# The last five output tiles of the mixer behind the up pairs one to five, one each, with the doubled weight requests behind them

### What does this kernel compute?

```python
def layer(x, ...):                                   # four of them, one after the other
    z = rmsnorm(x, g_pre_mix) @ w_in
    ya, yb = pooling(z), short_conv(z)               # group A, group B
    mix = concat(head_rmsnorm(ya), head_rmsnorm(yb)) @ w_out    # "output tiles": 17 tiles of 128 rows
    x = x + rmsnorm(mix, g_post_mix)                 # "post", "residual"
    h = rmsnorm(x, g_pre_ffn)                        # "pre"
    g, v = causal_dwconv3(h @ w_up)                  # 22 "up pairs": 128 columns of g and of v
    f = (silu(g) * v) @ w_down
    x = x + rmsnorm(f, g_post_ffn)
```

### Which lines change?

Output tiles 12 to 16 are multiplied after up pairs 1, 2, 3, 4, 5 instead of 1, 3, 5, 7, 9. Their post norms come in loops 2 to 6 (before: 2, 4, 6, 8, 10) and their pre norms in loops 3 to 7 (before: 3, 5, 7, 9, 11). The four weight units of the output product count as read after 6 pairs instead of 10, which changes the order in which slots are given out, and the loops that request two units are 8 to 15 instead of 5, 7, 9 and 11 to 15.

```diff
-UP_STEPS = {1: 12, 3: 13, 5: 14, 7: 15, 9: 16}
-O_FREED = 10
-UP_TWO = (5, 7, 9, 11, 12, 13, 14, 15)
-UP_POSTS = {0: (11,), 2: (12,), 4: (13,), 6: (14,), 8: (15,), 10: (16,)}
-UP_NORMS = {0: (10,), 1: (11,), 3: (12,), 5: (13,), 7: (14,), 9: (15,), 11: (16,)}
+UP_STEPS = {1: 12, 2: 13, 3: 14, 4: 15, 5: 16}
+O_FREED = 6
+UP_TWO = (8, 9, 10, 11, 12, 13, 14, 15)
+UP_POSTS = {0: (11,), 2: (12,), 3: (13,), 4: (14,), 5: (15,), 6: (16,)}
+UP_NORMS = {0: (10,), 1: (11,), 3: (12,), 4: (13,), 5: (14,), 6: (15,), 7: (16,)}
```

### What did one profiled run look like?

The page is one execution under the profiler, slowest core; times in us unless marked ns, Lnnn a source line. Parts: engine busy times, 40 slices in busy tenths (PEclk is TensorE's granted clock), DMA queues, the critical chain, the costliest instruction groups (busy, mean ns, idle before and its releaser), DMA issues.

```text
span 2736.1 us, 44733 instructions; the slowest of 8 cores (2720.4 to 2736.1 us)
## 1 busy us (share of the span) xinstructions
PE 2656.4 (97%) x14544; PEld 1409.7 (52%) x14544; DVE 1859.2 (68%) x1973; ACT 1321.9 (48%) x2203; POOL 1206.7 (44%) x1771
## 2 busy tenths in 40 slices
PE   6899899999999999999999999999999999999998
PEld 4554344665555444566455544456645554445653
DVE  5887664775478785577457878557746887846764
ACT  4765442553366553355246654335425665424542
POOL 5774342343466443244256644234425654424431
PEclk9999999999999999999999999999999999999999
DMA  8659995844834885774473579486446477828432
GB/s 193 138 163 145 135 162 132 165 70 94 177 95 114 169 174 102 152 141 70 114 163 93 143 157 181 98 164 106 70 134 142 116 153 147 170 87 172 70 70 79
DMA packets 221220, 356.96 MB, mean 130 GB/s; under 512 B 141568, under 2 KB 142720, under 8 KB 220992
## 3 DMA queue, kind: packets, MB, share of 16 engines
q0 software_dynamic: 45504, 164.12, 36.6%
q1 hardware_dynamic: 175488, 189.98, 27.4%
HBM read 415.79 MB, written 69.84 MB: 177 GB/s over the span
## 4 chain that ended last, share of the span: by engine, by line
PE 80%; DVE 8%; issue 4%; DMA 3%; POOL 3%; ACT 1%; DVEq 0%; POOLq 0%; SPq 0%; ACTq 0%
PE psum_all L674 24%; PE psum_all L634 22%; PE psum_all L653 15%; PE psum_all L560 12%; PE psum_all L606 6%; DVE sb_r L1006 2%; DMA sb_h<-sb_hs 2%; DVE sb_r L1010 1%; POOL sb_r L1252 1%; DVE sb_hs L908 1%; DVE sb_r L977 1%; DVE sb_tp L923 1%; DMA sb_x<-xp 1%; PE psum_all L630 1%; POOL sb_ss L1158 1%
## 5 line engine op out<-in xcount | busy, mean ns | idle before, releaser
L1252 POOL TENSOR_TENSOR sb_r<-sb_r 128x1024 bf16<-128x1024 f32 (+1 forms) x176 | 429.2, 2438 | 654.4 <-DVE sb_r L1021 393.0
L674 PE MATMUL psum_all<-sb_h,sb_w 128*128 128x370 bf16 x4224 | 662.6, 320 | 0.3 <-DVE sb_tp L923 0.3
L653 PE MATMUL psum_all<-sb_h,sb_w 128*128 128x512 bf16 x2816 | 616.8, 380 | 16.8 <-DVE sb_r L1010 10.1
L634 PE MATMUL psum_all<-sb_w,sb_r 128*128 128x512 bf16 x2816 | 609.8, 379 | 0.0
L674 PEld LDWEIGHTS psum_all<-sb_h,sb_w 128*128 128x128 bf16 x4224 | 413.3, 98 | 249.4 <-issue 0.6
L560 PE MATMUL psum_all<-sb_h,sb_w 128*128 128x368 bf16 (+2 forms) x3072 | 499.4, 317 | 19.6 <-DVE sb_r L967 13.0
L653 PEld LDWEIGHTS psum_all<-sb_h,sb_w 128*128 128x128 bf16 x2816 | 274.5, 98 | 353.6 <-issue 28.2
L634 PEld LDWEIGHTS psum_all<-sb_w,sb_r 128*128 128x128 bf16 x2816 | 275.2, 98 | 332.5 <-issue 1.6
L560 PEld LDWEIGHTS psum_all<-sb_h,sb_w 128*128 128x128 bf16 x3072 | 300.8, 99 | 195.6 <-issue 27.9
L923 DVE SCALAR_TENSOR_TENSOR sb_tp<-psum_all,sb_ss,sb_g 128x1024 f32<-128x1024 f32 x128 | 164.3, 1284 | 347.9 <-POOL sb_ss L1158 347.9
L1017 DVE SCALAR_TENSOR_TENSOR sb_r<-psum_all,sb_vec,sb_r 128x1104 f32<-128x1104 f32 (+2 forms) x224 | 246.7, 1119 | 144.0 <-ACT sb_r L830 144.0
(11 more groups left out here) (76 smaller groups left out, 2210.2 us busy)
## 6 DMA issues: line engine op xcount, KB each, us to landing
sb_w<-wts POOLq DMA_DIRECT2D x312, 512.0 KB, 9.4
res<-sb_x SPq DMA_DIRECT2D x112, 512.0 KB, 3.5
sb_x<-res SPq DMA_DIRECT2D x112, 512.0 KB, 5.5
sb_x<-xp SPq DMA_DIRECT2D x32, 512.0 KB, 7.6
sb_g<-gains SPq DMA_DIRECT2D x16, 512.0 KB, 15.3
yp<-sb_x SPq DMA_DIRECT2D x16, 512.0 KB, 2.9
sb_h<-sb_hs SPq DMA_TRANSPOSE x128, 3.2
res<-sb_x SPq DMA_DIRECT2D x7, 256.0 KB, 7.7
```

What stands on the lines that cost most here:

```text
L634: m = pe.i.matmul(bank(2 * k + hf, 0, 512, p), src[kt].ap(a - base, a - base + p), w.ap(c0, c0 + 512), start=kt == 0, stop=kt == NPAIR - 1)
L653: m = pe.i.matmul(bank(ua_pair[l, i, t_] * 2 + c, 0, 512), w.ap(c0, c0 + 128), hv[kt].ap(512 * c, 512 * c + 512), start=kt == 0, stop=kt = ...
L674: m = pe.i.matmul(bank(k, 0, 370), w.ap(c0, c0 + 128), hv[kt].ap(a - 2, a + 368), start=kt == 0, stop=kt == KT - 1)
L1252: pool.i.tensor_tensor(dst, b_r[:, g:g + n], b_r[:, v:v + n], ALU.mult).then_inc(P_GATE.h, P_GATE.up((l, blk, i)))
```

### What were the times without the change?

| what | us |
|---|---|
| profiled execution, its own time / span of the slowest core | 2737.61 / 2736.1 |
| TensorE busy | 2656.4 (97%) |
| VectorE / ScalarE / GpSimd busy | 1859.2 / 1321.9 / 1206.7 |
| matmuls of the up pairs of block a (L653): busy, idle just before them | 616.8, 16.8 (10.1 of it until VectorE L1010) |
| post norms (L923): busy, idle just before them | 164.3, 347.9 (until GpSimd L1158) |
| granted clock of TensorE | 0.993 to 0.996 of full on all cores |
| a weight unit, from request to landing | 9.4 (median) |

### What happened to the run time?

The edit cost 0.75% of the run time.

The changed kernel takes 2749.7 us (median of 4 runs, 2747.11 to 2750.12) against 2728.69 us (median of 3 runs, 2727.19 to 2731.62); the ratio is 1.0075, with a 95% interval of 1.0057 to 1.0092. It is slower, by less than 1%. In some runs the cores of one die or of both are over 1% slower at a lower clock, as in a fourth run of the kernel before (3214.85 us, with which its median is 2730.15); such runs and cores are left out here. In the profiles the median core of a die goes from 2723.3 to 2745.0 us (die 0) and from 2724.2 to 2745.8 us (die 1), that is by about 21.6 us. The profiled span of the slowest core rises only from 2736.1 to 2748.5 us, because on that core of the kernel before one transposing transfer of a tile of h came late, with 10.12 us of idle VectorE; no other core waited more than 3.4 us for such a transfer at that line (L908).

A forecast was written before the change was run, and what follows sets the result against it. TensorE bounds the stage, VectorE just as long; packed tiles make VectorE's loop with GpSimd the longer. Waits of 5.7 and about 0.9 us, less 0.8, net 6 us a layer, 24 in all: 2755 us, range 2740 to 2768.

The forecast's parts named there:

- The length of the loop: VectorE and GpSimd, up pairs with a tile: 17.65 - 5.16, about 12.5 us, against TensorE's 10.4; VectorE falls back 2.1 a loop.
- four pairs of banks hide the first slip: PSUM banks between TensorE and VectorE: TensorE runs unstalled from 914.14 through eleven products, three tiles and the half tile.
- Where the waits fall: TensorE, layer 1: waits some 5.7 us at pair 7's second product, near 964.4, about 0.9 on the next two.
- The size: Whole kernel: net 6 us lost a layer, 24 in all, after some 0.8 us of earlier idle time goes.
- The weight requests: Weight loads for the up pairs: requests stay about three pairs ahead, so their new order costs nothing.
- The rivals: Root-first run, packed tiles: VectorE's work or five tiles' traffic can't be carried, ratio stays 1.005 to 1.009; no chance given.
- The outcome slower by over 2%: Whole kernel: banks hide nothing and a weight unit comes late, some 14 us a layer, 2788 us; chance 0.06.

### Why was the prediction right?

**The main cause of the loss** is the loop that VectorE and GpSimd go through together for each pair that has an output tile. The root that a post norm needs, a small operation, stands on GpSimd behind the gate of the pair before (the product of the pair's two halves), and that gate (2.35 us) can start only when VectorE has added the last tap. So VectorE stands idle for 3.4 us ahead of each post norm, and its loop takes 12.4 us where TensorE's pair and tile take 10.36. After a few such loops TensorE waits for PSUM banks that VectorE has not yet read. The number that shows it: with nothing changed but the root asked ahead of the gate, the packed order went from 2745.0 to 2718.2 us on the median core of a die, the post norms came 10.36 us apart, and TensorE's new waits were gone.

**The length of the loop: right.** The forecast took the 17.65 us from one post norm to the next in the kernel before, where a tile came with every second pair, and took off the 5.16 us of a pair's four taps: 12.5 us. The changed kernel showed 12.41, 12.39 and 12.71, and 11.22 for the first, which has no pre norm. The forecast put the post norm of tile 16 48.7 us behind that of tile 12; it came 48.73 us behind (916.47 to 965.20).

**That four pairs of banks hide the first slip: right.** VectorE falls back about 2 us a loop, and TensorE still runs without a wait through tiles 13 to 16. Only at the first product of pair 6 does it wait.

**Where the waits fall: wrong, without effect on the sum.** The forecast had TensorE run on until the second product of pair 7 and wait there some 5.7 us for tile 16's banks. It stopped three products earlier, at the first product of pair 6, for the banks of tile 15 (2.80 us), and at the place forecast for only 1.64. The forecast's own distances put that earlier wait at some 3.4 us (tile 15's banks free near 957.4, wanted near 954.0); it looked only at the last tile. The place doesn't matter for the sum, since TensorE can't get past the moment at which VectorE frees tile 16's banks: the second product of pair 7 was forecast to start about 56 us after the first of pair 2, and it started 55.8 us after it (911.03 to 966.86).

**The size: 24 us forecast, 21 measured** (2728.69 to 2749.7 us; 21.6 on the median cores). The forecast had TensorE lose 6.6 us a layer with the change and 0.8 us without it; the net, 5.8, it rounded up to 6 and took four times. Both terms can be read from the stretch that starts with tile 12 and ends at the first down product of a layer. With the root ahead of the gate TensorE has no wait in it, and it takes 153.9 us in every layer, with packed and with spread tiles alike. It takes 154.3 to 155.0 us in the kernel before and 160.3 to 160.6 us in the changed one (core 2). So TensorE loses 6.4 to 6.7 us a layer with the change and 0.4 to 1.1 us without it, a net 23.1 us in four layers. Layer 1, from which the forecast was read, is the one that lost most before (1.1 us), so its own net is 5.3 us and that of the others 5.9 to 6.0; that the rounding up made up for this is luck, but a small one. The whole program, whose time differs by some us from core to core, grew by 1.5 us less than these stretches on the median core; why is open.

**The weight requests: right.** With the tiles moved and the requests left as they were the ratio to the kernel before was 1.0072 (1.0056 to 1.0088), the whole loss; with the requests moved alone it was 0.9993 (0.9971 to 1.0015). With both, a weight unit lands 11.3 us after its request (median) where it was 9.4 us before; no wait of TensorE ahead of the up pairs ends with a weight.

**The rivals.** That VectorE can't carry the work of five tiles in a row, or that their stores, loads and transposing copies collide, is ruled out: with the root ahead of the gate all of it stayed packed and none of the new waits was left. That a lower clock behind the waits costs the time is ruled out too: in layer 1 the stretch takes 160.29 us on a core whose clock fell and 160.31 us on one whose clock didn't. The outcome slower by over 2% needed a weight unit that comes late as well, and none did.

### What carries over to other kernels?

Before work of several engines is packed closer, add up the whole loop that they go through together, with the waits that one engine spends on another, at the new rate: a wait of 3.4 us that was harmless once in two pairs made VectorE's loop the limit once it came in every pair, with no engine but TensorE over 70% busy. A short operation that another engine waits for should not stand behind a long one in the program order of its engine, when its own input is ready earlier. Buffers between engines hide a deficit of 2 us a round for a few rounds only, so read how much of that slack a tuned kernel has already used.

### What did the runs show of the hardware?

The residual (L932) takes 1.22 us alone and 1.91 us when GpSimd's gate runs beside it. With the root ahead of the gate and packed tiles, a gate ran from 911.47 to 913.82 and the residual from 912.99 to 914.90: it ended about one residual's length after the gate, as if it had been held until then. The taps and post norms, which read one operand from PSUM, keep their 1.28 us; the post norm at 911.60 ran beside the same gate. The Trainium skill ("SBUF — State Buffer", section "Who interferes with whom") says that a VectorE instruction with two SBUF inputs contends with a GpSimd instruction that reads SBUF, and one with at most one such input doesn't, outside of some modes; the trace agrees, with 1.91 us against 1.22 for the residual, whose two inputs are in SBUF, and 1.28 us with and without a gate for the post norm.

In layer 1 of the changed kernel TensorE's granted clock fell after the wait of 2.80 us for tile 15 on four cores (2, 3, 5 and 6) and not on the other four: on core 2 it was 0.70 of full from 952.4 to 958.0, a mixture of 1.2 and 2.4 GHz, and on core 4 it stayed 1.00 after the same wait.

```profile
946.00:952.40 6.40, 3.63 (x24) 1.60 (x22) 2.75 (x4) 0.95 (x1) 3.62 (x4) 1.00 0.79 207
952.40:958.00 5.60, 5.34 (x17) 2.22 (x19) 5.50 (x5) 3.85 (x7) 0.74 (x2) 0.70 0.57 96
958.00:965.00 7.00, 6.64 (x31) 2.84 (x29) 3.13 (x4) 1.74 (x3) 3.80 (x5) 1.00 0.78 187
```

These are stretches of core 2: us, busy time of TensorE, its weight loads, VectorE, ScalarE and GpSimd, granted clock, DMA share, GB/s. The slower products cost nothing there, since TensorE had to wait for VectorE anyway: the wait for tile 16 on that core was 0.74 us instead of 1.64, and the stretch from tile 12 to the first down product took 160.29 us against 160.31 on core 4. This is one reason why idle time alone understates the loss: 15.3 us more idle time on core 2, but 23.1 us more in the four stretches.
